# A diffusion backbone layer with a mixture of experts: neighbouring rows of w_gate and w_up on one partition

**Profiler page.** One profiled execution on the slowest core, in us unless ns is written; L12 is line 12 of the kernel. 1 busy time (PEld: TensorE's weight loads), 2 busy tenths in 40 slices (PEclk: granted clock), 3 DMA queues, 4 the chain that ended last, 5 costly groups with the idle time before them and its releaser, 6 DMA issues.

```text
span 1004.1 us, 13883 instructions
## 1 busy us (share of the span) xinstructions
PE 930.5 (93%) x5299; PEld 454.3 (45%) x5299; DVE 421.3 (42%) x748; ACT 256.3 (26%) x532; POOL 44.6 (4%) x59
## 2 busy tenths in 40 slices
PE   2799999989899999769999999999999999999993
PEld 0443644555566545454344434443444344434431
DVE  0414613666777613454234423442343234323436
ACT  3322312366666534420111011101110111011102
POOL 0000100100000001220000000000000000000004
PEclk9789999999999999969999999999999999999997
DMA  9963504400000260348999999999999999999922
GB/s 327 387 242 121 184 31 168 168 1 1 1 1 1 85 251 1 106 166 316 380 370 366 387 374 370 361 391 370 370 367 390 366 374 364 391 367 370 371 88 85
DMA packets 109096, 246.73 MB, mean 246 GB/s; under 512 B 8404, under 2 KB 8572, under 8 KB 109064
## 3 DMA queue, kind: packets, MB, share of 16 engines
q1 hardware_dynamic: 105664, 244.36, 65.8%
q10 hardware_dynamic: 3400, 1.94, 0.7%
HBM read 244.18 MB, written 2.10 MB: 245 GB/s over the span
## 4 chain that ended last, share of the span: by engine, by line
PE 89%; DVE 3%; DMA 3%; ACT 2%; issue 2%; POOL 1%; SPq 0%; POOLq 0%; DVEq 0%; ACTq 0%
PE PS L745 24%; PE PS L793 11%; PE PS L516 10%; PE PS L721 9%; PE PS L733 6%; PE PS L657 6%; PE PS L609 4%; PE PS L734 3%; PE PS L593 3%; DMA mslot<-in_w_mod 3%; PE PS L436 2%; PE PS L574 2%; ACT Pb L964 1%; PE PS L595 1%; PE PS L438 1%
## 5 line engine op out<-in xcount | busy, mean ns | idle before, releaser
L745 PE MATMUL PS<-slot,xT 128*64 128x512 f32 x1024 | 249.8, 605 | 0.0
L1403 DVE TENSOR_TENSOR acc<-PS,acc 128x512 f32<-128x512 f32 x128 | 88.2, 691 | 218.3 <-PE PS L734 218.3
L745 PEld LDWEIGHTS PS<-slot,xT 128*64 128x64 f32 x1024 | 62.4, 136 | 117.1 <-issue 117.0
L793 PE MATMUL PS<-slot,hidT 128*64 128x512 f32 x512 | 113.4, 595 | 0.8 <-DVE hidT L1415 0.8
L516 PE MATMUL PS<-win,hT 128*128 128x512 f32 (+1 forms) x256 | 103.7, 555 | 0.0
L1034 ACT ACTIVATE xT<-PS,modcol 128x128 f32<-128x128 f32 x64 | 24.1, 457 | 297.8 <-PE PS L721 297.8
L721 PE MATMUL PS<-M,xparts 128*128 128x128 bf16 x1536 | 93.0, 222 | 1.5 <-DVE M L1379 1.5
L721 PEld LDWEIGHTS PS<-M,xparts 128*128 128x128 bf16 x1536 | 89.1, 99 | 5.9 <-issue 5.8
L733 PEld LDWEIGHTS PS<-yH,MT 128*128 128x128 f32 x136 | 25.3, 186 | 102.2 <-DVE acc L1403 62.5
L516 PEld LDWEIGHTS PS<-win,hT 128*128 128x128 f32 x256 | 48.1, 195 | 45.4 <-issue 42.8
L733 PE MATMUL PS<-yH,MT 128*128 128x512 f32 x136 | 66.8, 491 | 0.2 <-DVE bss L1449 0.2
(11 more groups left out here) (202 smaller groups left out, 923.4 us busy)
## 6 DMA issues: line engine op xcount, KB each, us to landing
slot<-in_w_gate SPq DMA_DIRECT2D x128, 512.0 KB, 9.5
slot<-in_w_up SPq DMA_DIRECT2D x128, 512.0 KB, 9.7
slot<-in_w_down SPq DMA_DIRECT2D x64, 1024.0 KB, 6.9
mslot<-in_w_mod SPq DMA_DIRECT2D x12, 2048.0 KB, 9.0
win<-in_w_in SPq DMA_DIRECT2D x3, 2048.0 KB, 20.2
wout<-in_w_out SPq DMA_DIRECT2D x1, 4096.0 KB, 13.8
xin<-in_x SPq DMA_DIRECT2D x1, 2048.0 KB, 15.8
x<-in_x SPq DMA_DIRECT2D x1, 2048.0 KB, 7.8
```

The lines of the kernel that those rows point to most:

```text
L745: last = mm(PS[CAP * e:CAP * (e + 1), 3 + m, :], xT[:, k, CAP * e:CAP * (e + 1)], slot[j][:, e, k % 4, :], start=(k == 0), stop=(k == KD - 1))
L793: last = mm(PS[CAP * e:CAP * (e + 1), 6 + n, :], hidT[:, f, CAP * e:CAP * (e + 1)], down_slot(4 + f // 2)[:, e, f % 2, n * 512:(n + 1) * 512],
L1403: tt(a, PS[:, (6, 7, 5)[s % 3], :], a, ALU.add).then_inc(acc_added, 1)
```

**Old kernel.**

| | before |
|---|---|
| median of 3 runs | 1002.98 us (1000.89 to 1003.2) |
| profiled execution, its span | 1004.1 us |
| TensorE busy | 930.5 us (93%) |
| VectorE busy | 421.3 us (42%) |
| ScalarE busy | 256.3 us (26%) |
| GpSimd busy | 44.6 us (4%) |
| HBM read | 244.18 MB, 245 GB/s over the span |
| chain that ended last | PE 89%, DVE 3%, DMA 3%, ACT 2%, issue 2% |

**Computes.**

```python
def hierarchical_moe(h, w_group, b_group, w_router, b_router, w_gate, w_up, w_down):
    g_logits = (h @ w_group + b_group).astype(jnp.float32)          # 4 groups
    ...
    e_logits = (h @ w_router + b_router).astype(jnp.float32)        # 32 experts, 8 in a group
    ...
    def per_sample(args):
        hs, cs = args
        gate = jnp.einsum('td,edf->tef', hs, w_gate)                # w_gate (32, 1024, 512)
        up = jnp.einsum('td,edf->tef', hs, w_up)                    # w_up   (32, 1024, 512)
        act = jax.nn.silu(gate) * up * cs[..., None]
        return jnp.einsum('tef,efd->td', act, w_down)               # w_down (32, 512, 1024)

# in the layer:
hx = rms_norm(x, ffn_pre_norm[l]) * (1 + sc2) + sh2
fx = hierarchical_moe(hx, w_group[l], b_group[l], w_router[l], b_router[l], w_gate[l], w_up[l], w_down[l])
x = x + g2 * rms_norm(fx, ffn_post_norm[l])
```

**Change tried.** Two neighbouring rows of w_gate and w_up go to one partition: of each 256 rows, partition p now holds rows 2p and 2p+1 (4 KB contiguous in HBM), where it held rows p and p+128 (twice 2 KB). All that meets them follows: the ScalarE copy that makes xn2 reads with a stride of two and writes in the new order, the transposes of x1 read every second column, the spread of the last modulation chunks does so too, wr is loaded in 4 transfers for each of its two parts, and ffn_pre is loaded by a transfer of its own on ScalarE's queue.

```diff
--- before.py
+++ after.py
@@ -207,8 +207,9 @@
     wr = keep("wr", [P, KD, NG + NE], F32)
     rbias = keep("rbias", [P, NG + NE], F32)
     sink = keep("sink", [P, 8], F32)
-    stage = keep("stage", [40, P], F32)
-    ncol = keep("ncol", [P, 24], F32)
+    stage = keep("stage", [32, P], F32)
+    ncol = keep("ncol", [P, 16], F32)
+    ncol_ffn = keep("ncol_ffn", [P, KD], F32)
     modcol = keep("modcol", [P, 4, 2, KD], F32)
     NS = 6 + 8 + 4 + 4 + 4
     ss = keep("ss", [P, NS], F32)
@@ -329,6 +330,10 @@
 
             return slot[j][:, :, :, :].rearrange("p e k n -> p (e k n)").rearrange("p (e k n) -> p e k n", e=2, k=2)
 
+        def paired(v, k):
+
+            return v[:, k // 2 * 2 * P + k % 2:(k // 2 + 1) * 2 * P:2]
+
         def both(ti):
 
             return PS[:, 2 * ti:2 * ti + 2, :].rearrange("p b n -> p (b n)")
@@ -337,13 +342,13 @@
 
             return i if i < 4 else i % 2
 
-        SMALL = 16 * 7
+        SMALL = 16 * 14
 
 
         @block.sync
         def _(sp):
             row = lambda v, k: v.rearrange("(k p) -> k p", p=P)
-            for v, a in ((c[0], 0), (c_ctx, 8), (attn_pre[0], 16), (ffn_pre[0], 24), (a_out[0], 32), (b_out[0], 36)):
+            for v, a in ((c[0], 0), (c_ctx, 8), (attn_pre[0], 16), (a_out[0], 24), (b_out[0], 28)):
                 n = v.shape[0] // P
                 sp.dma_start(stage[a:a + n, :], row(v, n)).then_inc(stage_in, 16)
 
@@ -379,7 +384,7 @@
                 for e in range(2):
                     sp.dma_start(slot[j][:, e, 2 * h:2 * h + 2, :],
                                  w[bass.ds(pair * 2 + e, 1), at_:at_ + rows, :].rearrange(
-                                     "a (k p) n -> p (a k) n", p=P)).then_inc(slot_full[i], 16)
+                                     "a (p k) n -> p (a k) n", p=P)).then_inc(slot_full[i], 16)
 
             def load_slot(j, pair):
                 for h in range(2):
@@ -422,9 +427,9 @@
         def _(pe):
             mm, tr = nc.tensor.matmul, nc.tensor.transpose
 
-            pe.wait_ge(stage_in, 96)
+            pe.wait_ge(stage_in, 80)
             pe.wait_ge(cst_in, 32)
-            tr(PS[:, 7, 0:40], stage[:, :], ident[0:40, 0:40]).then_inc(cols_done, 1)
+            tr(PS[:, 7, 0:32], stage[:, :], ident[0:32, 0:32]).then_inc(cols_done, 1)
 
             def mod_chunk(i):
 
@@ -449,8 +454,8 @@
                     last = mm(PS[:, 7, :], k_("selb"), modrow[:, :], start=True, stop=True)
                 else:
                     for b in range(4):
-                        last = mm(PS[:, 7, 2 * b:2 * b + 2], modrow[:, b * P:(b + 1) * P], k_("sel2"),
-                                  start=True, stop=True)
+                        row = modrow[:, b * P:(b + 1) * P] if i < 6 else paired(modrow[:, :], b)
+                        last = mm(PS[:, 7, 2 * b:2 * b + 2], row, k_("sel2"), start=True, stop=True)
                 last.then_inc(modx_done, 1)
 
             pe.wait_ge(spad_ready, 2)
@@ -665,7 +670,7 @@
                     pe.wait_ge(h2T_a, ti)
                     pe.wait_ge(h2T_d, ti)
                 for k in range(KD):
-                    last = tr(PS[:, k // 4, (k % 4) * P:(k % 4 + 1) * P], x1[:, ti, k * P:(k + 1) * P], ident)
+                    last = tr(PS[:, k // 4, (k % 4) * P:(k % 4 + 1) * P], paired(x1[:, ti, :], k), ident)
                 last.then_inc(h2t_done, 1)
 
             def logits(ti):
@@ -829,8 +834,13 @@
                 return v.rearrange("(a n) -> a n", a=1).to_broadcast(shape)
 
             act.dma_start(bmod[:, :], b_mod[0].rearrange("(i n) -> i n", n=CHUNK)).then_inc(bmod_in, 16)
-            act.dma_start(wr[:, :, 0:NG], w_group[0].rearrange("(k p) n -> p k n", p=P)).then_inc(small_in, 16)
-            act.dma_start(wr[:, :, NG:], w_router[0].rearrange("(k p) n -> p k n", p=P)).then_inc(small_in, 16)
+            for v, a, b in ((w_group, 0, NG), (w_router, NG, NG + NE)):
+                for k2 in range(KD // 2):
+                    act.dma_start(wr[:, 2 * k2:2 * k2 + 2, a:b],
+                                  v[0][k2 * 2 * P:(k2 + 1) * 2 * P, :].rearrange("(p k) n -> p k n", k=2)
+                                  ).then_inc(small_in, 16)
+            act.dma_start(ncol_ffn[:, :].rearrange("p (a k) -> p a k", k=2),
+                          ffn_pre[0].rearrange("(a p k) -> p a k", p=P, k=2)).then_inc(small_in, 16)
             act.dma_start(rbias[:, 0:NG], spread(b_group[0], [P, NG])).then_inc(small_in, 16)
             act.dma_start(rbias[:, NG:], spread(b_router[0], [P, NE])).then_inc(small_in, 16)
             act.dma_start(sink[:, :], spread(a_sink[0], [P, 8])).then_inc(small_in, 16)
@@ -939,7 +949,7 @@
 
             def oT_out(pr):
                 act.wait_ge(ont_done, pr + 1)
-                fn(oT[pr // 4][:, pr % 4, :], PS[:, 7, :], ACT.Copy, scale=ncol[:, 16 + pr:17 + pr]).then_inc(oT_ready, 1)
+                fn(oT[pr // 4][:, pr % 4, :], PS[:, 7, :], ACT.Copy, scale=ncol[:, 8 + pr:9 + pr]).then_inc(oT_ready, 1)
 
             def group_squares(g, tiles=range(NT)):
 
@@ -1013,7 +1023,8 @@
                 act.wait_ge(ffn_rstd, ti + 1)
                 if ti >= 2:
                     act.wait_ge(rest_ready, ti - 1)
-                fn(xn2[:, ti % 2, :], x1[:, ti, :], ACT.Copy, scale=rstd[:, S_FFN + ti:S_FFN + ti + 1]).then_inc(xn2_ready, 1)
+                fn(xn2[:, ti % 2, :].rearrange("p (a k c) -> p a k c", a=KD // 2, k=2),
+                   x1[:, ti, :].rearrange("p (a c k) -> p a k c", a=KD // 2, k=2), ACT.Copy, scale=rstd[:, S_FFN + ti:S_FFN + ti + 1]).then_inc(xn2_ready, 1)
                 act.wait_ge(xn2_ready, ti + 1)
                 fn(xparts[:, 0, ti, :], xn2[:, ti % 2, :], ACT.Copy).then_inc(high_cut, 1)
                 if ti + 1 < NT:
@@ -1089,7 +1100,7 @@
             cp(beforeb[:, :], raw("before"))
             V_.memset(onesb[:, :], 1.0).then_inc(bf_ready, 1)
             dve.wait_ge(spad_ready, 2)
-            cp(ncol[:, :], PS[:, 7, 16:40]).then_inc(ncol_ready, 1)
+            cp(ncol[:, :], PS[:, 7, 16:32]).then_inc(ncol_ready, 1)
 
             def mod_take(i):
 
@@ -1107,8 +1118,8 @@
                     if which % 2 == 0:
                         last = cp(dst, src)
                     else:
-                        base = 8 * (which // 2) + 4 * half
-                        last = V_.scalar_tensor_tensor(out=dst, in0=src, scalar=1.0, in1=ncol[:, base:base + 4],
+                        gain = (ncol if which == 1 else ncol_ffn)[:, 4 * half:4 * half + 4]
+                        last = V_.scalar_tensor_tensor(out=dst, in0=src, scalar=1.0, in1=gain,
                                                        op0=ALU.add, op1=ALU.mult)
                 last.then_inc(modx_taken, 1)
 
```

**Outcome.** Run time went up by 0.74%.

| | before | after |
|---|---|---|
| median | 1002.99 us (1000.89 to 1005.5, 6 runs) | 1008.2 us (1007.85 to 1013.94, 6 runs) |
| ratio after/before, 95% interval | | 1.0074 (1.0050 to 1.0098) |
| profiled execution, its span | 1004.1 us | 1012.1 us |
| Silu of the modulation starts | 12.48 us | 23.91 us |
| first matmul of the q/k/v projection | 52.1 us | 59.5 us |

A forecast was written before the change was run, and what follows sets the result against it. The prediction took TensorE to bound the expert loop: 0 us for packets, 0 to 1 us each for strided reads and the late Silu, at most 0.3 us back; about +0.5 us, so 1003.5 us, range 1000.5 to 1007.5.

The forecast's parts named there:

- The size of the delay: ScalarE's queue ahead of the first Silu: seven more issues at 0.4 to 0.7 us put it off by 3 to 5 us.
- The slack: Start, before the transposes of x: ScalarE's squares and scales end about 5 us early, swallowing the Silu's delay; 0 to 1 us.
- The expert loop: Bound by TensorE, 33.67 us per pair of experts, no wait for weight slots; 4 KB packets count 0 us.
- The strided reads: Transposes' 32 weight loads at stride two: 0 to 1 us in all; the last token tile's eight stand on the path.
- The stronger way to slower: Start and transposes: issues of 1.2 us or more, Silu 8.5 us late, weight loads at twice their time; 1009 us; slower 0.18.

**Why the prediction was wrong, and what it had right.**

**The main cause.** The change puts nine transfers (eight for wr, one for ncol_ffn) where there were two, on the DMA queue that ScalarE issues, ahead of its first Silu. ScalarE needed 20.2 us to issue all that stands there from wr to g2p, before 8.8 us. The Silu came at 23.91 us for 12.48 us, and the q/k/v projection started at 59.5 us for 52.1 us. With those nine transfers issued only after the Silu, and everything else of the change kept, the kernel took 1003.0 us, 1.0013 times the kernel before (1.0001 to 1.0024), where the changed one took 1.0074 times (1.0050 to 1.0098, and 1.0048 to 1.0101 when it was run again). So about six of the seven thousandths are these issues.

**The size of the delay was the step that failed.** The prediction priced seven more issues at 0.4 to 0.7 us each, 3 to 5 us in all, from the two transfers for wr that it saw (0.41 and 0.60 us). Those stood first in the queue. In the changed kernel the first seven for wr took 0.63 to 0.89 us, but the eighth 2.18 us, ncol_ffn 3.05 us, and the transfer for rbias behind it, which the change does not touch, 4.62 us for 1.07 us before. The added delay was 11.43 us. Later rows of the profile before had already shown issues of 1.2 to 1.5 us for the last four of the queue, and the prediction kept them for its case against itself instead of its sum. In the changed kernel those four took only 0.62 to 1.55 us; the excess sits in the eighth transfer for wr and the two issues behind it.

**The slack was read nearly right.** It was put at about 5 us: the second modulation chunk waited for its weights until 29.86 us, and ScalarE's squares and scales were done about 5 us before they were needed, as the kernel before shows (the last scales end at 30.22 us, the spread of the second chunk starts at 35.57 us):

```profile
28.03 2.19 ACT L862 ACTIVATE xin<-xin,rstd 128x1024 f32<-128x1024 f32 x2 [1.85 <-POOL rstd L1488]
```

The profile of the changed kernel shows 6.0 us absorbed (11.43 us of delay at the Silu, 5.46 us at the matmuls that spread the second chunk). Beyond the slack the delay passes on one to one: a Silu at 18.35, 23.45 and 23.91 us had those matmuls start at 35.37, 40.46 and 41.03 us, 17.0 to 17.1 us later each time. (A Silu at 20.88 us gave 38.80 us, 17.9 us later; there the last two matmuls of the first chunk took 1.85 us for 0.98 to 1.05 us.) With a Silu at 8.25 or 10.11 us they started at 35.64 and 36.19 us, near the 35.57 us of before: below the slack an earlier Silu is worth nothing.

**A term was missing: TensorE's clock.** The prediction moved the transposes of x and left their length alone. The timeline of the changed kernel, with the idle time ahead of a group in brackets:

```profile
41.03 1.87 PE L458 MATMUL PS<-cst,modrow 128*128 128x2 f32 x8 [5.73 <-ACT modrow L859]
...
42.76 5.36 PE L473 MATMUL PS<-cst,xin 128*128 128x128 f32 x24
```

Spread and transposes took 2.0 us longer than before (1.87 for 1.05 us, 5.36 for 4.21 us). Windows of the changed kernel (us, busy of PE, PEld, DVE, ACT, POOL, granted clock, DMA share, GB/s) show the clock, where 0.50 is the level of 1.2 GHz and 1.00 that of 2.4 GHz:

```profile
32.00:34.00 2.00, 2.00 (x9) 0.18 (x2) 0.00 (x0) 1.97 (x4) 0.00 (x0) 0.50 1.03 399
41.00:48.00 7.00, 6.97 (x32) 6.69 (x32) 2.36 (x6) 1.15 (x3) 0.00 (x0) 0.50 1.05 387
```

Both groups ran at the lower level. Before, the clock was 0.93 from 34 to 38 us and 0.50 from 38 to 40 us, so a part ran at the higher one. The pause of 5.73 us ahead of the spread (0.69 us before) did not bring the clock down: it was 1.00 from 28 to 30 us and already 0.50 from 32 to 34 us, while TensorE worked; whether the pause kept it down is not shown. Nor does it take a delay to get such lengths. In the kernel before with only the loads of w_gate and w_up paired, after the same pause of 0.69 us:

```profile
35.40 1.86 PE L452 MATMUL PS<-cst,modrow 128*128 128x2 f32 x8 [0.69 <-ACT modrow L849]
37.12 4.87 PE L468 MATMUL PS<-cst,xin 128*128 128x128 f32 x24
```

And with wr loaded by eight transfers, where the transposes started only 0.3 us late, they took 5.36 us as well. So the 2.0 us belong to the low clock, but how much of them the delayed Silu causes is not shown; no run changed the clock alone.

**Which of the new transfers.** The loss does not split into fixed prices, since 6 us of delay are free. With only the eight transfers for wr ahead of the Silu (paired rows), the Silu stood at 20.88 us and the kernel took 1.0039 times the time before; with only that for ncol_ffn ahead, 10.11 us and 1.0018 times; with both, 23.91 us and 1.0074 times. In the kernel before, with nothing changed but wr loaded by eight transfers of the old row order, the same bytes, the Silu stood at 18.35 us and the ratio was 1.0021 (1.0003 to 1.0040). So of the 11.4 us the number of transfers makes 5.9, ncol_ffn 2.6 to 3.0, and 2.5 are left between the old and the paired order of wr; 2.0 of them lie in the eight issues (7.0 us paired, 5.0 us in the old order), the rest was not separated. These come from one or two profiles each.

**The expert loop was right.** It was said to be bound by TensorE, and larger packets to be worth 0 us. With only those loads paired the kernel took 1002.66 us, 1.0006 times the kernel before (0.9996 to 1.0016); the DMA share in the loop fell from 1.01 to 0.94, and from the first to the last matmul of w_gate and w_up it is 524.0 us before and after.

**The strided reads were right too.** 0 to 1 us was expected. The eight weight loads of the last token tile took

```profile
432.12 1.58 PEld L673 LDWEIGHTS PS<-cst,x 128*128 128x128 f32 x8 [4.29 <-DVE x L1304]
```

1.58 us for 1.57 us before. In each of the other three tiles seven of the loads took 0.91 us for 0.80 us and the eight matmuls 1.11 us for 1.04 us. Over all four tiles the weight loads went from 161 to 209 ns in the mean and their matmuls from 311 to 318 ns, 0.2 us of TensorE in all; the ScalarE copy went from 1146 to 1230 ns, off the path.

**The stronger way to slower** that the prediction named, issues of 1.2 us and more, is the one that came. It gave the Silu 8.5 us of delay and 1009 us, of which it took part from weight loads at twice their time; the delay was larger, those loads cost 0.2 us, and longer matmuls at the low clock came in their place. (Its sum does not come out either: 3 us and another 1.57 us for each of four tiles, 6.3 us, would be about 1012 us.) The forecast of 1003.5 us, 0.5 us over the kernel before, is near what the kernel needs once its issues are out of the way (1003.0 us, 1.0013 times).

**With the Trainium skill.** "Perfetto Trace Analysis", in What "DMA-bound" means, names as one of the limits an issuing engine whose sequencer track is solid DMA slices, and says that those slices are the generation of descriptors and not the movement of data. The trace agrees: ACTq issues almost without a gap from 0.73 to 22.53 us, and the transfers for wr land 6.6 to 16.7 us after their issues. "DMA: Bandwidth & Descriptors", in Issuing engines are not separate DMA queues, calls the time that a sequencer takes to start a DMA "usually small relative to the DMA itself". In the trace each issue was indeed shorter than its transfer (4.62 us against 14.3 us to landing for rbias, the longest), but in sum it was not small for what waited: 20.2 us of issues stood in front of a Silu of 0.25 us.

**What stays open.** Why an issue late in the queue takes 2 to 5 us, whether by the number of transfers outstanding, by their pieces, or by the large loads of w_mod that share the DMA engines, was not separated. Two rows bear on it. The long issues of the changed kernel (2.18, 3.05 and 4.62 us, from 7.51 to 17.43 us) fall almost wholly into the 9.80 us that SyncE took to issue one 2 MB load of w_mod (from 7.25 us); the next five, from 17.46 us on, took 0.62 to 0.71 us. And behind the same eight transfers for wr, but issued at 58.7 us, the transfer for ncol_ffn took 1.25 us and not 3.05 us. So the number of transfers in front does not settle the price by itself. Open is also the rest of 0.1 to 2.4 us that is left with the nine transfers issued late (0.7 to 2.9 us with only the eight for wr issued late, and the Silu at 10.11 us), and whether the low clock in the q/k/v projection comes more often with the change: three of ten runs of the changed kernel took 1013 us or more, and none of the kernel before over 1005.5 us.

**What to carry to other kernels.**

A transfer costs the engine that issues it, too: count what stands in program order between the start and the first instruction that others wait for, and price an issue added there by the slowest rows of that queue, not by the first. Here seven issues at 1.48 us would have given 10.4 us for the 11.43 us measured, near enough for a bound, though partly by luck: seven of the transfers for wr took 0.63 to 0.89 us, the two other new ones 2.18 and 3.05 us, and the unchanged one behind them 4.62 us. Then compare the delay with the slack, which is the only free part. Small loads that are needed late belong behind the work that is needed early: moved from 2 us to 52 us, nine of them gave back nearly all of the loss.

**What the runs showed of the hardware.**

- The issue of one and the same 4 KB transfer took ScalarE 0.41 us with three issues in front of it and 3.05 us with the eight transfers for wr there as well; an unchanged transfer of 2 KB went from 1.07 to 4.62 us (4.72 us in a second profile). Behind the same eight, but 49 us later, the 4 KB transfer took 1.25 us.
- The same bytes of wr in eight transfers instead of two raised the packets of the small queue from 3400 to 3496, 16 for each of the six more, and the issue time from wr to g2p from 8.8 to 14.7 us. In the paired order of rows, at the same number of packets, the eight issues took 7.0 us for 5.0 us.
- Packets of 4 KB for 2 KB moved the same 372 GB/s or so with a DMA share of 0.94 to 0.96 instead of 1.01.
- The granted clock fell to 0.66 or 0.73 in one 10 us window of the q/k/v projection in some executions and not in others, and such executions needed 3 us more for it (135.0 and 135.1 us, for 132.1 us).
- A recorded clock of 1.00 does not always go with matmuls at full speed: in the kernel with only ncol_ffn's transfer issued late the profile has 1.00 from 20 to 60 us, yet its spreads at 27.35 and 38.80 us took 1.87 us each, as at 0.50, where 1.05 us goes with 0.93 to 1.00.
- Weight loads of 128x128 f32 read with a stride of two took 209 ns for 161 ns in the mean, and 0.07 us a tile of eight on TensorE.
